# A two-block transformer kernel on one core: a reordered opening, and rotary tables made later

## What was changed

The queue now loads weight unit 0 first, then the input in four parts with a semaphore each, then unit 1, `wab` and the vectors, units 2 and 3, the positions and the constants. ScalarE and VectorE split unit 0 first, then each input part as it lands, then the other units. TensorE runs ten matmuls on a tile of zeros, then unit 0 block by block, then the two-head projection, then units 1 to 3 one after another in place of `first_step`. The angles of the rotary tables are made in eleven parts at chosen steps of the inverse; the two sines are taken in `a_out` after its second unit, and the sign is put on after the first layer norm. A SiLU on one element is put at the start of ScalarE's work.

```diff
+ROPE_AT = {12: 0, 13: 1, 14: 2, 15: 3, 17: 4, 19: 5, 20: 6, 22: 7, 23: 8, 25: 9, 27: 10}
+WARM_UP = 10
...
 # sync engine
-            sp.dma_start(vec[:], io["vec"]).then_inc(ld_small, 16)
-            sp.dma_start(pos[64:96, :], io["pos"]).then_inc(ld_small, 16)
-            sp.dma_start(wab[:], io["w_ab"]).then_inc(ld_small, 16)
-            for k in range(KT):
-                sp.dma_start(hf[:, k, :], io["x"][:, k, :]).then_inc(ld_x, 16)
...
                 if p.first == 0:
-                    load(p, 0, 0)
+                    load(p, 0, 0, 0, 1)
+                    for j in range(KT // 2):
+                        sp.dma_start(hf[:, 2 * j:2 * j + 2, :], io["x"][:, 2 * j:2 * j + 2, :]).then_inc(ld_x[j], 16)
+                    load(p, 0, 0, 1, 2)
+                    sp.dma_start(wab[:], io["w_ab"]).then_inc(ld_small, 16)
+                    sp.dma_start(vec[:], io["vec"]).then_inc(ld_small, 16)
+                    load(p, 0, 0, 2, SLOTS)
+                    sp.dma_start(pos[64:96, :], io["pos"]).then_inc(ld_small, 16)
                     sp.dma_start(cm[:], io["cm"]).then_inc(ld_cm, 16)
...
 # ScalarE
-            act.wait_ge(ang_ready, 1)
-            nc.scalar.activation(cs[64:96, 1, :], tb[64:96, 1, 0:SEQ], ACT.Sin)
-            nc.scalar.activation(cs[64:96, 0, :], ab[64:96, 1, 0:SEQ], ACT.Sin).then_inc(cs_ready, 1)
+            act.wait_ge(eps_ready, 1)
+            mine(nc.scalar.activation(small[:, 312:313], eps_of(LN_EPS), ACT.Silu))
+            split_hi(act, 0, 0, KT)
             for k in range(KT):
-                act.wait_ge(ld_x, 16 * KT)
+                act.wait_ge(ld_x[k // 2], 16)
                 rhs_round("x", k, hf[:, k, :], TOK)
-            for s in range(SLOTS):
+            for s in range(1, SLOTS):
                 split_hi(act, 0, s, KT)
+            act.wait_ge(ld_small, 48)
...
+                    if name == "a_out" and u == 1:
+                        act.wait_ge(ang_ready, 1)
+                        nc.scalar.activation(cs[R, 1, :], cs[R, 1, :], ACT.Sin)
+                        nc.scalar.activation(cs[R, 0, :], cs[R, 0, :], ACT.Sin).then_inc(cs_ready, 1)
                     if name == "a_out" and u == SLOTS:
                         act.wait_ge(ld_c, 16)
                         nc.scalar.activation(cb[:], cb[:], ACT.Silu).then_inc(c_ready, 1)
...
 # VectorE: the angle steps at the start are taken out, and come back as rope_angles(part)
+            nc.vector.memset(sb[:, 0, 0:P], 0.0).then_inc(warm_ready, 1)
+            split_lo(dve, 0, 0, KT)
             for k in range(KT):
+                dve.wait_ge(ld_x[k // 2], 16)
                 rhs_rest("x", k, hf[:, k, :], TOK)
-            for s in range(SLOTS):
+            for s in range(1, SLOTS - 1):
                 split_lo(dve, 0, s, KT)
             dve.wait_ge(mm_ab, 1)
             nc.vector.tensor_copy(abt[0:16, :], ps[7][0:16, 0:TOK]).then_inc(ab_ready, 1)
...
+            split_lo(dve, 0, SLOTS - 1, KT)
+            dve.wait_ge(ld_small, 48)
+            def rope_angles(part):
+                if part == 0:
+                    step(nc.vector.tensor_copy(ang, pos[R, :]))
+                    step(nc.vector.tensor_scalar(ang, ang, vec[R, V_INVF:V_INVF + 1], None, ALU.mult))
+                if part == 1:
+                    step(nc.vector.tensor_scalar(n_i.bitcast(I32), ang, 1.0 / (2 * np.pi), None, ALU.mult))
+                    step(nc.vector.tensor_copy(n_f, n_i.bitcast(I32)))
+                if 2 <= part < 5:
+                    step(nc.vector.scalar_tensor_tensor(ang, n_f, -TWO_PI[part - 2], ang, ALU.mult, ALU.add))
+                if part == 5:
+                    into_range(ang, -1.0, ALU.is_gt)
...
+                if part == 10:
+                    nc.vector.tensor_scalar(cs[R, 0, :], ang_c, PI_IN, -PI_IN, ALU.min, ALU.max)
+                    nc.vector.tensor_scalar(cs[R, 1, :], ang, PI_IN, -PI_IN, ALU.min, ALU.max).then_inc(ang_ready, 1)
...
                 elif l:
                     mask_x((l, g))
+                if j in ROPE_AT:
+                    rope_angles(ROPE_AT[j])
...
             dve.wait_ge(c_ready, 1)
+            dve.wait_ge(cs_ready, 1)
+            step(nc.vector.tensor_scalar(cs[R, 1, :], cs[R, 1, :], vec[R, V_SIGN:V_SIGN + 1], None, ALU.mult))
             dve_hidden("up0", N_F0, V_FCONV)
...
 # TensorE
+            pe.wait_ge(warm_ready, 1)
+            for _ in range(WARM_UP):
+                nc.tensor.matmul(ps[4][:, 0:P], sb[:, 0, 0:P], sb[:, 0, 0:P], start=True, stop=True)
+            unit(0, 0, KT, TOK, lambda k: hhi[:, k, 0:TOK], lambda k: hlo[:, k, 0:TOK],
+                 k_wait=lambda k: pe.wait_ge(rhs_ready, RHS_AT["x"] + k + 1))
             pe.wait_ge(ld_small, 48)
-            pe.wait_ge(ld_x, 16 * KT)
             for k in range(KT):
+                pe.wait_ge(ld_x[k // 2], 16)
                 last = nc.tensor.matmul(ps[7][0:2 * HEADS, 0:TOK], wab[:, k, :], hf[:, k, :], start=k == 0, stop=k == KT - 1)
             last.then_inc(mm_ab, 1)
-            first_step(0, TOK, "x")
+            for u in range(1, SLOTS):
+                one(u)
```

More of the change, by code:

```diff
@@ L264, in build @@
         tiles_read = sem("tiles_read")
-        ld_x, ld_small, ld_cm, ld_ada = sem("ld_x"), sem("ld_small"), sem("ld_cm"), [sem("ld_ada0"), sem("ld_ada1")]
+        ld_x, ld_small, ld_cm, ld_ada = [sem(f"ld_x{j}") for j in range(KT // 2)], sem("ld_small"), sem("ld_cm"), [sem("ld_ada0"), sem("ld_ada1")]
         ld_c = sem("ld_c")
@@ L294, in build @@
         ld_dft, ang_ready, cs_ready, y_hi, y_lo = (sem(n) for n in ("ld_dft", "ang_ready", "cs_ready", "y_hi", "y_lo"))
+        warm_ready = sem("warm_ready")
         c_ready, b_tap, lo_added = sem("c_ready"), sem("b_tap"), sem("lo_added")
@@ L321, in first_of @@
             return ps[bank][:, 0:g * P].rearrange("p (g n) -> p g n", n=P)[:, :, 0]
+        R = slice(64, 96)
         def eps_of(eps):
@@ L418, in _, with load @@
         def _(sp):
-            sp.dma_start(vec[:], io["vec"]).then_inc(ld_small, 16)
-            sp.dma_start(pos[64:96, :], io["pos"]).then_inc(ld_small, 16)
-            sp.dma_start(wab[:], io["w_ab"]).then_inc(ld_small, 16)
-            for k in range(KT):
-                sp.dma_start(hf[:, k, :], io["x"][:, k, :]).then_inc(ld_x, 16)
-            def load(p, t, i):
-                for s in range(SLOTS):
+            def load(p, t, i, s0=0, s1=SLOTS):
+                for s in range(s0, s1):
                     if not isinstance(t, int) or t:
@@ L973, in _ @@
             nc.vector.memset(small[:, 0:1], 0.0).then_inc(tiles_read, SLOTS)
[L975 to L996, removed]
             nc.vector.memset(small[:, 316:317], LN_EPS)
             nc.vector.memset(small[:, 317:318], RMS_EPS).then_inc(eps_ready, 1)
-            dve.wait_ge(ld_x, 16 * KT)
+            nc.vector.memset(sb[:, 0, 0:P], 0.0).then_inc(warm_ready, 1)
+            split_lo(dve, 0, 0, KT)
             for k in range(KT):
+                dve.wait_ge(ld_x[k // 2], 16)
                 rhs_rest("x", k, hf[:, k, :], TOK)
-            for s in range(SLOTS):
+            for s in range(1, SLOTS - 1):
                 split_lo(dve, 0, s, KT)
@@ L1010, in _, with into_range @@
                                   abt[0:16, 0:META].unsqueeze(1).to_broadcast([16, HEADS, META])).then_inc(ab_ready, 1)
+            split_lo(dve, 0, SLOTS - 1, KT)
+            dve.wait_ge(ld_small, 48)
+            ang, n_i, n_f, wrap, ang_c = tb[R, 0, 0:SEQ], sb[R, 0, 0:SEQ], ab[R, 0, 0:SEQ], sb[R, 1, 0:SEQ], ab[R, 1, 0:SEQ]
+            def into_range(x, sign, test):
+                step(nc.vector.tensor_scalar(wrap, x, -sign * float(np.pi), sign * 2 * float(np.pi), test, ALU.mult))
+                step(nc.vector.tensor_tensor(x, x, wrap, ALU.add))
+            def rope_angles(part):
[9 more added lines that the diff above has]
+                    into_range(ang, -1.0, ALU.is_gt)
+                if part == 6:
+                    into_range(ang, 1.0, ALU.is_lt)
+                if part == 7:
+                    step(nc.vector.tensor_scalar(ang_c, ang, float(np.pi) / 2, None, ALU.add))
+                if part == 8:
+                    into_range(ang_c, -1.0, ALU.is_gt)
+                if part == 9:
+                    into_range(ang_c, 1.0, ALU.is_lt)
+                if part == 10:
+                    nc.vector.tensor_scalar(cs[R, 0, :], ang_c, PI_IN, -PI_IN, ALU.min, ALU.max)
+                    nc.vector.tensor_scalar(cs[R, 1, :], ang, PI_IN, -PI_IN, ALU.min, ALU.max).then_inc(ang_ready, 1)
             def conv(u, s):
```

## The program it belongs to

```python
def gated_deltanet(h, w_in, conv_w, a_log, dt_bias, norm_w, w_out):
    proj = h @ w_in
    qkv, z, b_raw, a_raw = jnp.split(proj, [...], axis=-1)
    qkv = silu(causal_dwconv(qkv, conv_w))           # q, k, v of 8 heads x 128
    ...
    beta = sigmoid(b_raw); g = -exp(a_log) * softplus(a_raw + dt_bias)
    o = chunk_gated_delta_rule(q, k, v, g, beta)     # solves a unit triangular system per chunk
    o = o * rsqrt(mean(o * o) + RMS_EPS) * norm_w * silu(z)
    return o @ w_out

def rope_tables(positions):
    inv_freq = 1.0 / (ROPE_THETA ** (arange(16) * 2.0 / 32))
    ang = positions.astype(float32)[..., None] * inv_freq
    return cos(ang), sin(ang)                        # used by the second block's attention

def reference(...):
    h = concat([meta, x])
    for i in range(2):
        mix = gated_deltanet(h, ...) if i == 0 else short_conv_mixer(h, ...)
        h = layer_norm(ALPHA * h + mix); h = layer_norm(ALPHA * h + conv_ffn(h, ...))
    return second_block(h[:, 16:], ...)
```

## Baseline

| | before |
|---|---|
| median of 3 runs (lowest, highest) | 1349.39 us (1346.76, 1352.8) |
| the profiled execution: its time, its span | 1349.53 us, 1347.8 us |
| TensorE busy | 1292.1 us, 96% of the span |
| VectorE busy | 1013.2 us, 75% |
| ScalarE busy | 688.9 us, 51% |
| share of TensorE in the chain that ended last | 74% |
| bytes moved | 244.57 MB, mean 181 GB/s |

### One profiled run, no edit

How to read it: one execution, slowest core, us unless ns; L and a number is a source line. 1 busy time by engine, 2 the same in 40 slices (tenths; PEclk the granted TensorE clock), 3 DMA queues, 4 the chain that set the end, 5 groups by cost and what they waited for, 6 DMA issues and landing times.

```text
span 1347.8 us, 27949 instructions
## 1 busy us (share of the span) xinstructions
PE 1292.1 (96%) x9974; PEld 1243.3 (92%) x9974; DVE 1013.2 (75%) x1829; ACT 688.9 (51%) x1107; POOL 45.0 (3%) x83
## 2 busy tenths in 40 slices
PE   6998999999999999999999989999999999999997
PEld 5998989899999999999998889998898889999986
DVE  6878655998888899898886777775665667777754
ACT  5854534565553444565553455554454554655531
POOL 0001000000001010000000000000000000000000
PEclk9999999999999999999999999999999999999999
DMA  6441101578888688478875355665454325555651
GB/s 225 148 149 33 48 25 55 173 241 283 270 297 295 205 281 294 143 257 282 274 255 181 108 169 178 183 203 188 133 195 145 125 94 157 159 185 186 214 179 44
DMA packets 65348, 244.57 MB, mean 181 GB/s; under 512 B 7264, under 2 KB 9600, under 8 KB 65280
## 3 DMA queue, kind: packets, MB, share of 16 engines
q1 hardware_dynamic: 54624, 204.70, 46.2%
q0 software_dynamic: 10656, 38.93, 9.5%
HBM read 242.56 MB, written 1.05 MB: 181 GB/s over the span
## 4 chain that ended last, share of the span: by engine, by line
PE 74%; DVE 5%; ACT 1%; issue 1%; DVEq 0%; ACTq 0%
PE ps L1653 17%; PE ps L1654 17%; PE ps L1655 17%; PE ps L1931 9%; PE ps L1932 5%; DVE wlo L381 1%; PE ps L1668 1%; PE ps L1674 1%; PE ps L1669 1%; PE ps L2079 1%; PE ps L2081 1%; PE ps L2080 1%; DVE xb L1322 1%; DVE xb L1352 1%; PE ps L2191 1%
## 5 line engine op out<-in xcount | busy, mean ns | idle before, releaser
L1653 PE MATMUL ps<-hhi,whi 128*128 128x258 f32 (+4 forms) x2016 | 576.0, 286 | 9.6 <-DVE ab L1521 3.6
L1654 PE MATMUL ps<-hlo,whi 128*128 128x258 f32 (+4 forms) x2016 | 572.4, 284 | 0.0
L1655 PE MATMUL ps<-hhi,wlo 128*128 128x258 f32 (+4 forms) x2016 | 572.0, 284 | 0.0
L374 ACT ACTIVATE whi<-raw 128x1024 fp32r<-128x1024 f32 (+1 forms) x360 | 399.9, 1113 | 300.6 <-PE ps L1655 189.8
L381 DVE TENSOR_TENSOR wlo<-raw,whi 128x1024 fp32r<-128x1024 f32 (+1 forms) x360 | 462.9, 1292 | 90.1 <-ACT whi L374 88.3
L1653 PEld LDWEIGHTS ps<-hhi,whi 128*128 128x128 f32 x2016 | 382.9, 190 | 10.9 <-issue 8.3
L1654 PEld LDWEIGHTS ps<-hlo,whi 128*128 128x128 f32 x2016 | 383.4, 190 | 0.3
L1655 PEld LDWEIGHTS ps<-hhi,wlo 128*128 128x128 f32 x2016 | 383.6, 190 | 0.0
L1931 PE MATMUL ps<-aboth,whi 128*128 128x512 f32 x528 | 185.6, 396 | 0.0
L1932 PE MATMUL ps<-aboth,wlo 128*128 128x256 f32 x528 | 147.6, 280 | 0.0
L1931 PEld LDWEIGHTS ps<-aboth,whi 128*128 128x128 f32 x528 | 99.2, 188 | 23.3
(11 more groups left out here) (376 smaller groups left out, 1562.2 us busy)
## 6 DMA issues: line engine op xcount, KB each, us to landing
raw<-in_w_up SPq DMA_DIRECT2D x176, 512.0 KB, 3.6
raw<-in_w_down SPq DMA_DIRECT2D x64, 704.0 KB, 4.2
ring<-in_ada_w POOLq DMA_DIRECT2D x72, 512.0 KB, 4.9
raw<-in_w_mix SPq DMA_DIRECT2D x48, 512.0 KB, 3.4
raw<-in_w_a_in SPq DMA_DIRECT2D x32, 512.0 KB, 3.5
raw<-in_w_b_cx SPq DMA_DIRECT2D x16, 512.0 KB, 4.8
raw<-in_w_a_out SPq DMA_DIRECT2D x8, 512.0 KB, 3.5
raw<-in_w_b_gate SPq DMA_DIRECT2D x8, 512.0 KB, 4.4
```

What stands on the lines that cost most here:

```text
L374: nc.scalar.activation(whi[:, s, 0:blocks * P], raw[:, s, 0:blocks * P], ACT.Copy).then_inc(hi_split, 1)
L1653: nc.tensor.matmul(out, whi[:, s, w], rhi(k0 + k), start=first and k == 0, stop=False)
L1654: nc.tensor.matmul(out, whi[:, s, w], rlo(k0 + k), start=False, stop=False)
L1655: ins = nc.tensor.matmul(out, wlo[:, s, w], rhi(k0 + k), start=False, stop=last and k == blocks - 1)
```

## A guess before measuring

The prediction took the serial chain ahead of TensorE's first weight unit to bound the opening, with loading nearly as long. It summed 4 us gained and 2 given back to 1347.0 us against 1349.4, range 1341.5 to 1352.0.

## Measured

The kernel needs nearly the same time, 0.19% less.

The changed kernel takes 1347.12 us against 1349.95 us (medians of 20 runs each). The ratio is 0.9981, with a 95% interval of 0.9972 to 0.9990: 0.19% faster, within half a per cent. One of the changed kernel's 20 runs took 4465.52 us and does not count in the ratio. Another comparison of the same two kernels gave 1347.68 against 1349.76 us, a ratio of 0.9978 (0.9966 to 0.9991).

The account below looks back on a forecast made before the run.

Parts of the forecast that it names:

- The opening: Start of the kernel, up to the fifth weight unit: it starts at 27.3 to 30.5 us in place of 32.37.
- The 3.55 MB to be loaded: Opening: bytes queued up to the last small load, expected to land at 13 to 14 us and start the two-head projection.
- units 1 to 3 and the gate matmuls: Opening, behind the projection: three quarters of TensorE's stretch from 18.10 to 32.37 us still follow, 10.7 us.
- The projection is halved: Opening, two-head projection: 6.3 us as before, or about half if the dummy matmuls leave the faster clock level.
- The merges: In the inverse: about 6 us of table work enter, most fits the gaps, 0.5 us charged.
- The output projection: On ScalarE: the sine adds a table load, the next SiLU reloads, sines take some 0.8 us; about 1.5 us lost.

## Afterwards

### Why the prediction was right, and where its steps were not

The main cause of the 0.19% is the shorter opening. It has two parts of about equal size. With the rotary tables taken out of it and nothing else changed, the first full matmul started at 16.26 us in place of 18.10, 1.8 us earlier. With unit 0 and the projection also run while the other units land, the fifth unit started at 27.10 us in place of 29.25, another 2.1 us. In the changed kernel TensorE reaches the fifth unit at 28.58 us in one profile and 27.10 in another, in place of 32.37. That is 3.8 or 5.3 us gained. The difference between the two profiles, 1.5 us, is a stretch of half clock on the projection (5.49 us against 3.84). The table steps in the merges take 1.1 us back. The rest moves with the clock, and differs from run to run.

- **The opening: 2 to 5 us gained, most likely 4.** Right in substance: 3.8 and 5.3 us, or 4.0 without the half clock in the profile of before (below). Unit 0 was expected at about 7 us (7.45), the projection at 13 to 14 us when the last small load lands (13.12). With the positions loaded ahead of two weight units the projection didn't wait for them, and the kernel took 1344.03 us. Three of its terms were off all the same, and the sum held by luck. The 3.55 MB to be loaded are 14.4 us at the 246 GB/s that were used, and not 13 to 14; the load landed at 13.1 us, as the queue moved more here, 299 GB/s over the first 20 us against 249 before. The projection at the faster level took 3.84 us, not half of 6.3; units 1 to 3 and the gate matmuls took 10.0 us, not 10.7, which was scaled from a stretch with half clock in it. These last two misses of 0.7 us cancel.
- **The projection is halved if the dummy matmuls leave the faster clock behind them.** The shorter time came, the reason didn't. It took 3.84 us in a kernel without dummy matmuls as well, and two profiles of equal time, with and without them, both had the fifth unit at 27.10 us. Unit 0 at the slower pace fits into the wait for the load.
- **The merges: 0.5 us lost, as most of the table work would fit VectorE's gaps.** Too small by half. In six profiles that have the table steps there, TensorE's lead over the kernel before fell by 1.07 to 1.09 us between the same two matmul groups (131.93 and 174.38 us before). With the table steps taken out of the merges it stayed (2.30 and 2.31 us). VectorE was free for 24.6 of 63 us there before, but the free time comes in pieces between two dependent steps: 0.8 us of table steps in a gap of 0.20 us put off the addition that ends a merge, `add_y`, and the next product waits for it. Put ahead of the merges, into VectorE's wait for the two-head projection, the steps cost no less: the lead fell by 1.6 us there.
- **The output projection: 1.5 us lost, as the sine adds a table load and the next SiLU reloads its table.** This step failed. The sines ran there in 0.8 us with no load of their own, and the SiLU behind them needed none. The first rounding behind the layer norm stands at 265.09 us before and at 263.76 after; the last one ahead of it at 235.28 and 233.93: the lead is 1.35 and 1.33 us, so nothing was lost. The sines ride on the set that a SiLU had loaded at 145.93 us. The other order needs a load: before, the sine came first, and the SiLU at 26.49 us then had to load its table. The whole kernel even has one load less, 21 and not 22, but that comes from the SiLU on one element at the start, and not from moving the sines: with the tables moved alone, the first load went to a rounding copy, the first SiLU loaded again at 23.37 us, and there were 22. The Trainium skill, "ScalarE: Activation LUTs", section "Table sets: the hidden batching unit", says that functions come in sets and that calls should be batched by set, not by function; the trace agrees, by the sines that needed no load behind a SiLU. The Trainium skill, same page, section "What ACT_TABLE_LOAD costs", gives about 1283 ns for one load; all loads here show 1283 ns.

So the forecast of about 2 us held by two errors that cancel in part, which is luck: 1.5 us were charged where nothing was lost, and 0.6 us too little where the merges are. (4 gained and 2 given back from 1349.4 us is also 1347.4, and not the 1347.0 that was stated.) From the changed kernel's first profile, 3.8 gained less 1.1 in the merges and about 1.3 in a stretch of half clock from 125 to 129 us is the lead of about 1.3 us behind the layer norm. In the second profile 5.3, with the same two losses, gave 2.8 us (262.29 against 265.09).

Of the 5.3 us, some 1.3 are the half clock that the profile of before had at 18 to 21 us: 13 matmuls, each 0.1 us slower than at full pace (0.23 against 0.13 us from one to the next). Without it the opening gains 4 us, the merges give 1.1 back, and 2.9 is left. The mean spans, at about equal mean clock (0.9912 and 0.9914), differ by 2.7 us. That the clock's share stays the same while its stretches change place is read from these means, not shown by a run that holds the clock. Five of the seven profiles with the tables moved have a stretch of half clock between 122 and 131 us, and the one profile of before has none there; whether the change brings it there stays open.

### What to carry to other kernels

Work that the end of the kernel needs shouldn't stand ahead of the first matmul; but before it is moved to an engine with idle time, look at the length of each gap and at what waits behind it, since work put into VectorE's 39% of idle time still cost 1.1 us here. What ended the first wait of this opening was the last small load in the queue, 32 KB behind two weight units of 512 KB: put what the first steps need ahead of the large transfers. Before a table load is charged, look which function the last load was made for: here a sine behind a SiLU needed no load, and a SiLU behind a sine did.

### What the runs showed of the hardware

A difference of a few microseconds in a kernel of this length has the size of what TensorE's clock does by itself. In 47 runs of the kernel before, the span went from 1343.5 us at a mean granted clock of 0.995 to 1352.1 at 0.988, some 1.1 us for each 0.001. Two profiles of the one changed kernel had their first recorded stretch of half clock at 13 us and at 122 us. Their ten dummy matmuls ended alike, at 5.9 us, but behind them unit 0 ran at full pace in the first profile, and in the second its matmuls followed at 0.23 us up to 10.2 us, which is the slower level. The Trainium skill, "TensorE: Matmul & The Clock Gate", Part 1 ("The HAM clock gate"), says that what the clock looks at runs freely, so that one kernel shows different numbers of slow matmuls from run to run; the two profiles agree.

The granted clock in the records doesn't tell everything. Without the dummy matmuls, unit 0 ran at 0.23 us a matmul from 7.3 to 12.9 us, the pace of the lower level, while the granted clock of 7 to 11 us reads 1.00:

```profile
7.00:11.00 4.00, 3.67 (x16) 3.70 (x17) 3.26 (x9) 2.54 (x5) 0.00 (x0) 1.00 1.03 394
```

There were 16 matmuls in 4 us, where the changed kernel's first profile had all 24 of unit 0 in the same window. At this kernel's start the pace of the matmuls has to be read, not the clock column.
